# The first stage's weights: loaded as f32 and cast on ScalarE and VectorE

**Trace summary.** The page is one execution under the profiler, slowest core; times in us unless marked ns, Lnnn a source line. Parts: engine busy times, 40 slices in busy tenths (PEclk is TensorE's granted clock), DMA queues, the critical chain, the costliest instruction groups (busy, mean ns, idle before and its releaser), DMA issues.

```text
span 2631.0 us, 46463 instructions; the slowest of 8 cores (2595.9 to 2631.0 us)
## 1 busy us (share of the span) xinstructions
PE 2298.6 (87%) x14656; PEld 1102.3 (42%) x14656; DVE 1247.9 (47%) x2939; ACT 1182.8 (45%) x2417; POOL 340.2 (13%) x337
## 2 busy tenths in 40 slices
PE   2667658699899999999999899899899989899998
PEld 1224225344444544444444444544444444544443
DVE  2425236334427666534426556542525756642625
ACT  2036017245362735546362453636355452635444
POOL 2701141000003022100002113100000313100000
PEclk9779779899999999999999999999999999999999
DMA  9999599685775334376675333447584533437583
GB/s 168 172 149 159 124 156 173 131 195 175 185 187 188 105 108 134 105 171 198 183 188 189 112 129 112 145 106 195 167 201 148 177 129 103 155 92 181 171 195 112
DMA packets 258698, 405.96 MB, mean 154 GB/s; under 512 B 35424, under 2 KB 139888, under 8 KB 256288
## 3 DMA queue, kind: packets, MB, share of 16 engines
q1 hardware_dynamic: 217584, 368.10, 49.5%
q0 software_dynamic: 40880, 34.88, 10.7%
HBM read 407.41 MB, written 64.75 MB: 179 GB/s over the span
## 4 chain that ended last, share of the span: by engine, by line
PE 61%; DVE 8%; another core or an unknown queue 6%; issue 6%; DMA 6%; ACT 5%; SPq 3%; POOL 3%; DVEq 0%; ACTq 0%; POOLq 0%
PE psum L395 32%; PE psum L568 9%; PE psum L588 7%; PE psum L621 6%; PE psum L404 2%; SPq L1490 2%; DMA win_s<-ret_w_in 2%; DMA arena<-wout_s 2%; DMA arena<-glu_s 2%; DVE small L903 1%; POOL small L1392 1%; DVE state L924 1%; PE psum L630 1%; PE psum L492 1%
## 5 line engine op out<-in xcount | busy, mean ns | idle before, releaser
L395 PE MATMUL psum<-hT,WS 128*128 128x512 bf16 x4096 | 937.3, 382 | 14.0 <-DMA WS<-win_s 8.0
L395 PEld LDWEIGHTS psum<-hT,WS 128*128 128x128 bf16 x4096 | 397.5, 98 | 474.6 <-issue 36.3
L395 PE MATMUL psum<-WS,hT 128*128 128x512 bf16 x1792 | 420.3, 391 | 80.7 <-DMA WS<-win_s 55.6
L1392 POOL TENSOR_TENSOR small<-small,mhalf 128x4 f32<-128x4 f32 (+1 forms) x148 | 117.9, 798 | 2167.8 <-DVE small L797 1533.7
L395 PEld LDWEIGHTS psum<-WS,hT 128*128 128x128 bf16 x1792 | 176.2, 100 | 299.8 <-issue 114.9
L568 PE MATMUL psum<-arena,yT 128*128 128x512 bf16 x1024 | 244.9, 400 | 47.9 <-DMA arena<-wout_s 45.4
L588 PE MATMUL psum<-arena,yT 128*128 128x512 bf16 x1024 | 226.2, 382 | 12.1 <-ACT yT L1208 12.1
L975 DVE SCALAR_TENSOR_TENSOR glu<-arena,psum 128x512 bf16<-128x512 f32 x96 | 65.8, 686 | 304.8 <-ACT arena L1298 304.8
L1124 ACT ACTIVATE junk<-psum 128x1024 bf16<-128x1024 f32 x64 | 65.4, 1021 | 314.2 <-PE psum L568 200.6
L621 PE MATMUL psum<-arena,WD 128*32 128x512 bf16 x3072 | 187.2, 386 | 12.0 <-DMA arena<-glu_s 12.0
L1182 ACT ACTIVATE xqT<-psum 128x512 bf16<-128x512 f32 x64 | 38.2, 597 | 312.4 <-PE psum L395 312.4
(11 more groups left out here) (103 smaller groups left out, 2588.3 us busy)
## 6 DMA issues: line engine op xcount, KB each, us to landing
WS<-win_s SPq DMA_DIRECT2D x736, 256.0 KB, 5.9
arena<-glu_s SPq DMA_DIRECT2D x384, 135.0 KB, 4.3
arena<-wout_s SPq DMA_DIRECT2D x48, 512.0 KB, 7.5
X<-x SPq DMA_DIRECT2D x32, 512.0 KB, 9.4
out<-X SPq DMA_DIRECT2D x32, 512.0 KB, 3.2
arena<-wout_s SPq DMA_DIRECT2D x16, 896.0 KB, 6.6
win_s<-ret_w_in POOLq DMA_DIRECT2D x12, 1024.0 KB, 83.2
glu_s<-glu SPq DMA_DIRECT2D x72, 128.5 KB, 4.0
```

The source lines that it names most:

```text
L395: ins = t.matmul(out, lhsT=lhs(k), rhs=rhs(k), start=(k == 0), stop=(k == 7))
L1392: p.tensor_tensor(out=x, in0=x, in1=mhalf[:, 0:n], op=ALU.pow).then_inc(s_rstd, 1)
```

**Old kernel.**

| what | us |
|---|---|
| time, median of 3 runs | 2631.62 (2627.72 to 2634.05) |
| the profiled execution, its own time | 2632.59 |
| its span on the slowest core (core 3) | 2631.0 |
| spans of the 8 cores | 2595.9 to 2631.0 |
| TensorE busy with matmuls | 2298.6 (87%) |
| VectorE, ScalarE, GpSimd busy | 1247.9, 1182.8, 340.2 |

**Task.**

```python
def reference(x, mem, positions, ...):
    mem_kv = rmsnorm(mem, mem_norm_g) @ w_mem_kv          # (1024, 1024) weights
    mem_k, mem_v = split into 4 heads of 128
    for i in range(2):
        h = rmsnorm(x, norm_pre_g[i])
        if i == 0:                                        # ret_w_in: (1024, 6144)
            branch, xq, gate = retention_branch(h @ ret_w_in[0], positions)
            w_out = ret_w_out[0]                          # (2048, 1024)
        else:                                             # conv_w_in: (1024, 5632)
            branch, xq, gate = conv_branch(h @ conv_w_in[0], ...)
            w_out = conv_w_out[0]
        xa = memory_attention(xq, mem_k, mem_v)
        y = concatenate([branch, xa]) * silu(gate)
        x = x + rmsnorm(y @ w_out, norm_post_g[i])
    return x
```

**Patch.** For the first stage (`n_first` = 56 pieces) SyncE's queue loads f32 pieces of 512 KB into the four rows of `X[1]`; ScalarE or VectorE casts each into its place in `WS`; the queue then writes the piece back to the bf16 copy in HBM, from which later stages load as before. GpSimd's casting DMAs for these 14 blocks are gone, and those of the other weights stand at other places of its program. The load of group 1's rows into `X[1]` comes later, as do its squares on ScalarE, and the row scales of the next stage on VectorE and GpSimd.

```diff
+        n_first = 4 * len(stage_blocks[0, 0])
+        by_vector = [i for i in range(n_first) if blocks[i // 4] in
+                     [("in0", 0, b) for b in (0, 5, 6, 8, 9, 10, 11)]]
...
+        def cast_done(n):
+            return (s_wcv, N.at("wcv", n)) if n in by_vector else (s_wca, N.at("wca", n))
...
+        def w_used(n):
+            w, u = blocks[n // 4], n % 4
+            return (s_wfree, N.at("wfree", (w, u))) if u < 3 else full(last_tile(w))
...
+                def cast_block(w):                                    # VectorE
+                    for n in range(4 * bnum[w], 4 * bnum[w] + 4):
+                        v.wait_ge(s_wst[n % 4], 16 * (n // 4 + 1))
+                        if n >= NWS:
+                            v.wait_ge(*w_used(n - NWS))
+                            v.wait_ge(s_wsv[n % NWS], 16 * (n // NWS))
+                        v.tensor_copy(out=WS[:, n % NWS].rearrange("p a b -> p (a b)"), in_=X[1][:, n % 4, :]
+                                      ).then_inc(s_wcv, 1)
...
+                def cast_block(w):                                    # ScalarE: the same waits, then
+                        a.activation(out=WS[:, n % NWS].rearrange("p a b -> p (a b)"), in_=X[1][:, n % 4, :],
+                                     func=AF.Copy).then_inc(s_wca, 1)
...
                 def layer0(g, s, first):                              # ScalarE
+                    if g == 0:
+                        for b in (1, 2):
+                            cast_block(("in0", 0, b))
                     if first:
                         mem_rows(s)
+                    if g == 0:
+                        for w in (("in0", 0, 3), ("in0", 0, 7), ("kv", 0, 0), ("kv", 0, 1)):
+                            cast_block(w)
                     mem_queries(0, g)
+                    if g == 0:
+                        cast_block(("in0", 0, 4))
...
                 row_scales(0, 0)                                      # VectorE
+                cast_block(("in0", 0, 0))
...
                         mem_keys(s)
                         if g == 0:
+                            cast_block(("in0", 0, 5))
...
+                    if g == 0:
+                        cast_block(("in0", 0, 6))
                     maximum(0, g, 0)
...
                     prob_in(0, g, 0)
+                    if g == 0:
+                        cast_block(("in0", 0, 8))
...
                     maximum(0, g, 3)
+                    if g == 0:
+                        cast_block(("in0", 0, 9))
...
                     prob_in(0, g, 3)
+                    if g == 0:
+                        cast_block(("in0", 0, 10))
...
                         minus_mean(g, c, 1)
+                        if g == 0 and c == 0:
+                            cast_block(("in0", 0, 11))
...
-                units = [("in", 0, b) for b in (0, 1, 2, 3, 7)] + [("kv", 0, b) for b in range(2)] + \
-                        [("in", 0, b) for b in (4, 5, 6, 8, 9, 10, 11)] + [("out", 0, b) for b in range(2)] + \
+                units = [("out", 0, b) for b in range(2)] + \
                         [("in", 1, b) for b in (6, 0, 1, 2, 3, 4, 5, 10, 7, 8, 9)] + [("out", 1, b) for b in range(2)]
...
                     for blk in range(4):                              # GpSimd, layer 0
                         rotated(g, blk)
-                        if g == 0:
-                            casts(6 + 2 * blk, 8 + 2 * blk)
-                            taps(3 * blk, 3 * blk + 3)
...
                     if g == 0:
-                        casts(14, 16)
+                        casts(0, 2)
+                    if g == min(1, ng - 1):
+                        casts(6, 12)
                     for c in range(NCH):
...
+                        if g == 0:
+                            casts(2 + c, 3 + c)
                     if g == 0:
-                        casts(16, 18)
+                        power(n_rs[nx[0]], 4, nx)
                     for c in range(NCH):
                         power(o_rs[c], 1, ("op", 0, g, c))
-                    if g == 0:
-                        casts(18, len(units))
+                    if g == min(1, ng - 1):
+                        casts(12, 15)
...
-                casts(0, 6)
...
+                def w_stage(i):                                       # SyncE
+                    kind, _, b = blocks[i // 4]
+                    src = (wkv_d if kind == "kv" else w_in_d[0]).rearrange("(k p) n -> p k n", p=128)
+                    if i >= 4:
+                        q.wait_ge(*cast_done(i - 4))
+                    q.dma_start(out=X[1][:, i % 4, :].rearrange("p (k n) -> p k n", k=2),
+                                in_=src[:, 2 * (i % 4):2 * (i % 4) + 2, b * 512:b * 512 + 512]).then_inc(s_wst[i % 4], 16)
+
+                def w_save(i):
+                    q.wait_ge(*cast_done(i))
+                    q.dma_start(out=w_home(blocks[i // 4])[:, 2 * (i % 4):2 * (i % 4) + 2, :], in_=WS[:, i % NWS]
+                                ).then_inc(s_wsv[i % NWS], 16)
...
+                        if 4 <= i < n_first + 4:                      # in w_until
+                            w_save(i - 4)
+                        if i < n_first:
+                            w_stage(i)
+                            continue
...
+                    elif g == 1:                                      # in x_load
+                        q.wait_ge(*cast_done(n_first - 4 + c))
...
                 for c in range(NCH):
                     x_load(0, c)
+                for i in range(4):
+                    issued[0] += 1
+                    w_stage(i)
                 mem_load(0)
...
                         wo_load(0, g, 0)
+                        if g == 0 and ng > 1:
+                            for c in range(NCH):
+                                x_load(1, c)
```

More of the change, by code:

```diff
@@ L262, in emit @@
         s_cast = {}
-        for b in range(2):
-            s_cast["kv", 0, b] = sem(f"wkv_cast{b}")
+        for b in range(11):
+            s_cast["in", 1, b] = sem(f"win1_cast{b}")
         for L in range(2):
-            for b in range(12 - L):
-                s_cast["in", L, b] = sem(f"win{L}_cast{b}")
             for b in range(2):
                 s_cast["out", L, b] = sem(f"wout{L}_cast{b}")
+        s_wst = [sem(f"w_staged{i}") for i in range(4)]
+        s_wca = sem("w_cast_scalar")
+        s_wcv = sem("w_cast_vector")
+        s_wsv = [sem(f"w_saved{i}") for i in range(NWS)]
         s_ws = [sem(f"ws_in{i}") for i in range(NWS)]
@@ L322, in wk @@
             return WS[:, piece(w, k), k % 2, :]
+        def cast_done(n):
+            return (s_wcv, N.at("wcv", n)) if n in by_vector else (s_wca, N.at("wca", n))
         def w_in(w, k):
             n = 4 * bnum[w] + k // 2
-            return s_ws[n % NWS], 16 * (n // NWS + 1)
+            if n < n_first:
+                return cast_done(n)
+            return s_ws[n % NWS], 16 * (n // NWS + 1 - len(range(n % NWS, n_first, NWS)))
+        def w_used(n):
+            w, u = blocks[n // 4], n % 4
+            return (s_wfree, N.at("wfree", (w, u))) if u < 3 else full(last_tile(w))
         def last_tile(w):
@@ L793, in rope_angles @@
                         v.wait_ge(s_ang, N.at("ang", (g, which, 4)))
+                def cast_block(w):
[6 more added lines that the diff above has]
+                                      ).then_inc(s_wcv, 1)
+                        N.up("wcv", n)
                 def mean_square(out, in_, key):
@@ L1017, in layer0 @@
                         minus_mean(g, c, 0)
-                        if c == 3:
+                        if g and c == 3:
                             row_scales(*nx)
@@ L1026, in layer0 @@
                         minus_mean(g, c, 1)
+                        if g == 0 and c == 0:
+                            cast_block(("in0", 0, 11))
                     tail(g, 1)
+                    if g == 0:
+                        row_scales(*nx)
                     mem_gate(0, g)
@@ L1127, in square @@
                     prior["sq"] = key
+                def cast_block(w):
+                    for n in range(4 * bnum[w], 4 * bnum[w] + 4):
+                        a.wait_ge(s_wst[n % 4], 16 * (n // 4 + 1))
+                        if n >= NWS:
+                            a.wait_ge(*w_used(n - NWS))
+                            a.wait_ge(s_wsv[n % NWS], 16 * (n // NWS))
+                        a.activation(out=WS[:, n % NWS].rearrange("p a b -> p (a b)"), in_=X[1][:, n % 4, :],
+                                     func=AF.Copy).then_inc(s_wca, 1)
+                        N.up("wca", n)
                 def rope_sines(g):
@@ L1275, in layer0 @@
                         gate(0, g, 4 * c + 3)
-                        if c in (1, 2):
-                            row_squares(*nx, 2 * c - 2)
-                            row_squares(*nx, 2 * c - 1)
+                        first_ = 1 if g else 2
+                        if c in (first_, first_ + 1):
```

(39 more changed lines are left out.)

**Outcome.** About level: a run takes 0.28% less time than it did.

The changed kernel took 2624.68 us (median of 18 executions) where the kernel before took 2635.11 us in its 18. In some executions of either kernel the cores of one die show a lower granted clock and the time is longer (up to 2954 us), and all ratios here leave these out. The ratio is 0.9972, with a 95% interval from 0.9959 to 0.9984. That is 0.3% less, some 7 us, where 86 us less had been forecast.

What follows compares the result with a forecast made beforehand. The first stage was taken as bound by its DMA engines, not TensorE. Ending it 55 to 65 us earlier and the second stage's 25 us made about 86 us in all: 2545 us, range 2500 to 2605.

Steps and rivals of the forecast that it cites:

- Weights some 28 us earlier at the head: Start of the first stage: staged weights arrive behind x at 20 to 25 us, not 52.8, about 28 us earlier.
- Traffic shorter by 15 us: First stage, 14 staged weight blocks: each costs 11.1 us of transfers instead of 12.2, about 15 us over the stage.
- Output weights cast earlier: Near the first stage's end: earlier-issued casts remove most of the 14 us wait and some idle time around it.
- Second stage 25 us shorter: Second stage, 322 to 520 us: spreading GpSimd's casts, which with traffic lost it 47 us, gives 25 us back.
- The way to the other side: First stage: casts behind work awaiting TensorE keep four slots full, 14 blocks each 8 us longer, near 2660 us; slower 0.09.

**Why the prediction was wrong.**

The main cause of the small gain: the first stage lasts about as long as its transfers, the change removed few of them, and part of what it removed came back as idle time of the DMA engines. On core 5 the DMA engines held 295 us of transfers in that stage before and 284 us after; it ended at 323.3 and 316.0 us. The 34 us that the median of the eight cores gained in the second stage were nearly all lost again in the third (147.8 to 179.7 us), where the change had moved casts.

- *Weights some 28 us earlier at the head, so the stage ends 28 us earlier.* This step failed. The weights came early (TensorE worked 18 us between 25 and 50 us, against 4 us before on the same core), but the end did not follow: 7 us on this core, 11 on the median one, for all causes together. The time in which TensorE stood at the head was not lost before the change, because the DMA engines were already full, casting ahead (the casting queue alone took 62% of them). The kernel before, core 5 (stretch, length; busy time of TensorE's matmuls and weight loads, VectorE, ScalarE, GpSimd; granted clock, DMA share, GB/s):

```profile
25.00:50.00 25.00, 4.05 (x20) 1.82 (x20) 3.39 (x3) 3.05 (x5) 0.00 (x0) 1.00 1.00 160
```

  The prediction had begun by calling the stage bound by its DMA engines, and then counted an idle TensorE as time to be won. No run moved the head alone.
- *Traffic shorter by 15 us (12.2 to 11.1 us a block).* Right in kind, and the term was larger than forecast. Against a kernel with only the other weights' casts spread as in the change, and nothing staged, staging took 24 us of transfers out of core 5's first stage (308 to 284), 1.7 us a block, and 20 us off its end on the median core. The spreading gave part of it back: alone it made that stage 9 us longer and the kernel 0.35% slower (1.0011 to 1.0058).
- *Output weights cast earlier, so most of the wait of 14 us goes.* The wait did shrink: TensorE stood 32.5 us for these weights on core 5 before, and 11.8 us after. What failed is that the earlier place was priced at nothing. The casts (4.19 MB, 34.5 us of all 16 engines between 100 and 175 us) now ran beside the staged loads, which landed in 22.9 us instead of 9, and TensorE stood 31.3 us in one piece waiting for a VectorE that waited for those loads (15.1 us when these casts came later). Without the casts of all output weights the first stage ended 38 us earlier; with layer 0's cast later in the same stage it ended 6 us earlier, and the wait for the output weights was 41.3 us.
- *Second stage 25 us shorter.* It was 34 us shorter, through the spreading and not the staging: with the other casts spread and nothing staged it took 157.0 us, against 157.4. The sum left out where the spread casts land. Layer 1's output weights, 4.2 MB, now come at the start of the third stage, and the convolution's copies stand behind them, as the first line of TensorE's waits in that stage on core 5 (473 to 657 us; total, times, longest) shows; the same answer of the kernel before has no such line:

```profile
PE psum L638 <- DMA arena<-glu_s: 30.2, 3, 21.9
```

  Without the casts of output weights the third stage took 147.2 us again, and the kernel about 2552 us, near the 2545 that had been forecast for the change itself. That nearness is luck: it takes leaving out casts that the kernel needs.
- *The way to the other side: casts stuck in the programs of ScalarE and VectorE, 8 us longer a block, 2660 us.* The staged loads were slow, but not for that reason. Between 100 and 200 us VectorE waited 39.8 us for the loads themselves, and only 13.5 us, once, for TensorE. With the casts of all output weights left out, 26 loads were issued between 100 and 175 us instead of 14, through the same slots and the same casts. With one of VectorE's casts moved behind the work it had held up, the first stage ended 6 us later on the median core, 5 us earlier on core 5, and the time was the same within the intervals (ratio 0.9957 against 0.9972). The sum was also off: 14 blocks of 8 us, less the 25 us of the second stage, give about 2719 us; 2660 takes off the whole forecast gain of 86 us.

The Trainium skill, "DMA: Bandwidth & Descriptors", section "Queues, rings and completion order", says that each DMA engine takes turns between the queues that have work for it. The traces fit that, though they do not show single turns: between 100 and 175 us, beside the casts, the two queues' shares add up to 1.03, and a staged load took 22.9 us instead of 9.

About 30 us of core 5's first stage are not covered by the sum of its transfers, before (29) as after (32). Most of that is the output projection, which runs for the last 29 us in both kernels, when the last of its weights have landed. Split there, the first stage of the kernel before and of the changed one give (columns as above):

```profile
0.00:294.50 294.50, 157.91 (x780) 72.39 (x780) 102.43 (x260) 80.47 (x175) 76.13 (x72) 0.81 0.99 168
294.50:323.30 28.80, 28.75 (x157) 14.01 (x158) 13.40 (x15) 5.42 (x8) 1.66 (x3) 0.93 0.17 33
```

```profile
0.00:286.80 286.80, 152.49 (x780) 74.06 (x781) 114.90 (x288) 108.92 (x203) 68.44 (x62) 0.76 0.95 228
286.80:316.00 29.20, 29.19 (x157) 14.06 (x158) 13.40 (x15) 5.42 (x8) 1.64 (x3) 0.92 0.46 64
```

Up to the landing (0.99 of 294.5 us, 0.95 of 286.8 us) about 292 us of transfers became 272, but the engines' idle time grew from about 3 us to 14, so the landing came only 8 us sooner. So the sum over the whole stage matches its end partly by chance: it also counts transfers that run beside the projection (share 0.17 before, 0.46 after). In the kernel with only the other casts spread that share is 0.47, which is most of why the sum there grew by 14 us on core 5 while the end came 1 us earlier.

Not settled: what makes the DMA engines idle in the changed kernel. Some of it lies between 175 and 200 us, where the DMA share falls to 0.78; no run tried the cause. Nor was it tried what sets the price of a transfer: the plain queue's rate while it was busy was 231 GB/s in the first stage before and 283 GB/s over that whole kernel.

**What to carry to other kernels.**

Where a stage's DMA engines are full, price a change by the transfer time that it removes from that stage, and not by the idle time of the engine that waits; an early start of the consumer wins nothing while the producer was already at work. A transfer that is moved must be charged to the stage where it lands, with the loads that it will run beside. And before staging data through SBUF, add up both queues' shares over the stage and price from them what the change removes and adds. Here the measured sums were 295 and 284 us and the ends 7 us apart; count the transfers up to the load that the stage's last work waits for, since what runs behind that load does not move the end.

**What the runs showed of the hardware.**

A casting transfer cost about the same per byte written wherever it was read: 4.19 MB in 34.5 us of all engines (121 GB/s) between 100 and 175 us of the changed kernel, 21.25 MB in 169 us (125 GB/s) in the first stage before, and 124 GB/s over the whole kernel before. I had not expected a plain load of 512 KB to take two and a half times as long (22.9 us against 9) beside a queue that moved only 4.2 MB in that time.
